# A hybrid decoder layer on one core: the first step's seven products spread over their token blocks, and late token rows in two pairs of rooms

## The chip, the cores and the metric

The kernel runs on one NeuronCore of a Trainium2 chip. The metric is device time in microseconds of one execution; three runs of the kernel before gave a median of 2194.35 us (2194.19 to 2195.32). Engines are named as in the profile: PE is TensorE (PEld its weight loads), DVE is VectorE, ACT is ScalarE, POOL is GpSimd, and SP is SyncE, which issues all loads and stores of this part (SPq is its DMA queue).

## The reference, cut to what matters

One layer: the stream is normalised, projected, sent through dilated window attention and a Mamba-2 scan side by side, and projected back. The change touches only the start of the projection.

```python
u = rms_norm(hid, norm_pre_w)                              # 2048 tokens x 1024
proj = jnp.einsum('bsd,de->bse', u, w_in.astype(u.dtype))  # 1024 x 6672
q, k, v, g_attn, z, xbc, dt_raw = jnp.split(proj, np.cumsum(sizes).tolist(), axis=-1)
```

## The kernel before, in words

**Steps.** The projection goes in 52 steps: 26 pairs of 128 weight columns, first for the early half of the 2048 tokens and then for the late half. Steps 0 to 3 are of kind q, step 4 of kind x. A step makes a 256 x 1024 block of the projection by a Strassen-Winograd scheme: seven products, A11, S2, A12, S3, S1, A22, S4 in this order. Each takes a quarter block of the weights (or a sum of such) against a token block: B11, T2, B21, T3, T1, T4, B22, where T1 = U12 - U11, T3 = U22 - U12, T2 = U22 - T1, T4 = U21 - T2. To keep float32 precision each operand is split in a high part and a low part, and a product is 12 matmuls of 128 x 512 (`dozen`, L1124 to L1126).

**Who does what.** ScalarE makes the high parts of weights (`high`, L676) and of token tiles (`token_high`, L689), and the squares of the rows (`square`, L680 and L683). GpSimd makes four weight sums (L587 to L596) and seven low parts a step (`low`, L603), and at the start some of the token sums. VectorE makes the low parts of token tiles (`token_low`, L867), normalises rows (`normalise`, L858 and L860), and reads the seven products from their banks (`read`, `read_fifth`; L902, L908). ScalarE reads the first product into c1 (`read_first`, L696). A product's bank is one of four, mm0 to mm3, and TensorE waits until an earlier product in it is read. Every queue is written by hand; semaphores count.

**The start.** The early half's rows (eight row tiles of 128 tokens; four lanes j, each with row tiles j and j+4) are loaded, normalised, summed, and turned on TensorE in 28 groups of four 128 x 128 transposes (`turn_rows`, L1177), seven groups a lane. In the kernel before all of B11 and B21 come first, then lane by lane B22, T1, T3, T2, T4. A11 of step 0 runs after the first of these; TensorE then makes the dt projection in two banks (`dt_part`, L1160 and L1161: four times eight small matmuls), and the other six products of step 0 wait for all 28 tiles.

**Late rows.** The late half's rows are normalised and summed in pairs in steps 0 to 3 (`PREP`), by VectorE at the start of the step (`normalise`) and behind its first read (`late_sums`, L889 to L894), in the rooms tok_tile0 and tok_tile1 with the sums in conv_in0 and conv_in1. SyncE stores them to DRAM (`store_rows`, L435), and when they have landed loads the next pair into the same two rooms (`load_x`, L410). Step 4's results are put in conv_in0 and conv_in1, so VectorE waits in step 4 for the last of these stores (`prep_out`, before L1053). Step results of kind q lie in fm0_0 and fm0_1 until `store_fm` (L423) has stored them; the next step's third read (A12, into fm0_0) waits for that (`free_fm`).

## Time and profile before

| what | us |
|---|---|
| median of three runs | 2194.35 |
| the profiled execution | 2193.86 |
| its span | 2192.1 |
| TensorE busy in the span | 2131.7 |
| VectorE busy | 1374.5 |
| GpSimd busy | 1443.0 |
| ScalarE busy | 1039.6 |

TensorE is busy for 97% of the span and its granted clock is full in nearly all slices. Its idle time lies at the start, where rows are turned, and in small waits later. All times in a timeline are from the span's start; a row gives the start, the duration, the engine with line and operation, and in brackets the idle time before it with what ended it.

### The profile page before, as it was taken

What the parts mean: (1) busy time and instruction counts of PE and PEld (TensorE: products, weight loads), DVE (VectorE), ACT (ScalarE), POOL (GpSimd) and SP (SyncE); (2) the same over time, 40 slices, a digit from 0 to 9 for tenths busy, and PEclk for the clock granted to TensorE, in tenths of its full rate; (3) what the DMA queues carried; (4) which work ended last, traced back from release to release, by engine and by line L of the source; (5) the groups of instructions that cost most, each with busy time, mean ns of one, the idle gap of its engine ahead of it and who ended that gap; (6) DMA issues with size and microseconds to landing.
All of it is one profiled execution on the core that took longest, in us unless ns stands there. A gap on an engine that the chain in (4) does not pass through costs nothing.

```text
span 2192.1 us, 34748 instructions
## 1 busy us (share of the span) xinstructions
PE 2131.7 (97%) x12009; PEld 1824.1 (83%) x12009; DVE 1374.5 (63%) x2581; ACT 1039.6 (47%) x2412; POOL 1443.0 (66%) x877
## 2 busy tenths in 40 slices
PE   6999999999999999999999999999997999999998
PEld 4778888888888887888889999999996788888877
DVE  7656666444556665363477777777777866766662
ACT  5334444343433443344357777777775622332231
POOL 5778888777678987777845564655642555655552
PEclk9999999999999999999999999999998899999999
DMA  4552333333623333343375656556547444434431
GB/s 152 198 182 88 111 109 116 115 97 122 224 94 99 96 125 106 109 122 97 115 168 127 155 135 145 120 146 155 135 110 250 153 140 145 139 125 135 135 104 58
DMA packets 261564, 288.23 MB, mean 131 GB/s; under 512 B 78516, under 2 KB 229232, under 8 KB 253328
## 3 DMA queue, kind: packets, MB, share of 16 engines
q1 hardware_dynamic: 260384, 278.68, 43.1%
q0 software_dynamic: 1008, 7.34, 0.8%
q8 instruction: 98, 1.61, 0.3%
q14 instruction: 74, 0.61, 0.1%
HBM read 195.80 MB, written 81.53 MB: 127 GB/s over the span
## 4 chain that ended last, share of the span: by engine, by line
PE 87%; DVE 4%; issue 3%; ACT 3%; DMA 2%; POOL 1%; SPq 0%; DVEq 0%; POOLq 0%; ACTq 0%
PE mm L1124 14%; PE mm L1126 14%; PE mm L1125 14%; PE ps_o L1885 9%; PE ps_t L1872 5%; PE ps_out L2481 5%; PE ps_out L2482 5%; PE ps_out L2488 5%; PE ps_s L1864 4%; PE ps_s L1865 3%; PE ps_y L2523 2%; PE turn L1226 2%; PE ps_state L2513 1%; PE ps_y L2504 1%; DMA tok_tile<-in_x_dram 1%
## 5 line engine op out<-in xcount | busy, mean ns | idle before, releaser
L1124 PE MATMUL mm<-b_hi,w_hi 128*128 128x512 f32 x1456 | 572.3, 393 | 8.3 <-DVE fm L902 6.5
L1126 PE MATMUL mm<-b_hi,w_lo 128*128 128x512 f32 x1456 | 567.9, 390 | 0.0
L1125 PE MATMUL mm<-b_lo,w_hi 128*128 128x512 f32 x1456 | 567.4, 390 | 0.0
L603 POOL TENSOR_TENSOR w_lo<-w_raw,w_hi 128x512 fp32r<-128x512 f32 x208 | 301.3, 1456 | 79.7 <-ACT w_hi L676 72.0
L1124 PEld LDWEIGHTS mm<-b_hi,w_hi 128*128 128x128 f32 x1456 | 273.9, 188 | 66.3 <-issue 10.4
L1126 PEld LDWEIGHTS mm<-b_hi,w_lo 128*128 128x128 f32 x1456 | 273.8, 188 | 57.6
L1125 PEld LDWEIGHTS mm<-b_lo,w_hi 128*128 128x128 f32 x1456 | 274.1, 188 | 55.6
L676 ACT ACTIVATE w_hi<-w_raw 128x512 fp32r<-128x512 f32 x208 | 130.8, 630 | 261.3 <-PE mm L1126 240.8
L1872 PE MATMUL ps_t<-ident_b,probs 128*128 128x128 f32 x1136 | 213.5, 278 | 6.3 <-ACT probs L1797 5.0
L902 DVE SCALAR_TENSOR_TENSOR fm<-mm,u 128x512 f32<-128x512 f32 x120 | 92.3, 769 | 181.9 <-PE mm L1126 181.7
L2481 PE MATMUL ps_out<-wo_hi,mix_hi 128*128 128x512 f32 x480 | 193.9, 404 | 1.3 <-ACT mix_hi L2374 1.3
L603 POOL TENSOR_TENSOR w_lo<-s_two,w_hi 128x512 fp32r<-128x512 f32 x104 | 143.6, 1381 | 73.6 <-ACT w_hi L676 73.6
L2482 PE MATMUL ps_out<-wo_lo,mix_hi 128*128 128x512 f32 x480 | 187.3, 390 | 0.0
L1727 DVE COPY probs_t<-ps_t 128x256 f32<-128x256 f32 (+3 forms) x384 | 172.2, 449 | 5.9 <-PE ps_t L1872 4.6
L1885 PE MATMUL ps_o<-v_cls,probs_t 128*128 128x64 f32 x1280 | 171.6, 265 | 0.0
L676 ACT ACTIVATE w_hi<-s_two 128x512 fp32r<-128x512 f32 x104 | 65.8, 632 | 210.0 <-PE mm L1126 137.1
L1885 PEld LDWEIGHTS ps_o<-v_cls,probs_t 128*128 128x128 f32 x1280 | 163.8, 192 | 0.0
L939 DVE SCALAR_TENSOR_TENSOR fm<-conv_in,taps,fm 128x1024 f32<-128x1024 f32 x72 | 146.2, 2030 | 21.1 <-ACT fm L721 19.4
L1872 PEld LDWEIGHTS ps_t<-ident_b,probs 128*128 128x128 f32 x1136 | 137.4, 141 | 25.8 <-ACT probs L1797 13.3
L1679 DVE CUSTOM_DVE_ANT_0 masked<-ps_s,near_mask 128x256 f32<-128x256 f32 (+1 forms) x256 | 106.4, 416 | 81.8 <-PE ps_s L1865 71.6
L1679 DVE CUSTOM_DVE_ANT_0 masked<-ps_s,class_mask 128x128 f32<-128x128 f32 (+3 forms) x256 | 123.9, 488 | 50.1 <-PE ps_s L1865 40.9
L1797 ACT ACTIVATE probs<-masked,cls_out 128x128 f32<-128x128 f32 (+3 forms) x256 | 141.5, 555 | 19.6 <-DVE cls_out L1679 19.6
(266 smaller groups left out, 4460.9 us busy)
## 6 DMA issues: line engine op xcount, KB each, us to landing
w_raw<-in_w_in_dram SPq DMA_DIRECT2D x52, 1024.0 KB, 5.3
feat<-fm SPq DMA_DIRECT2D x56, 512.0 KB, 5.0
tok<-tok_tile SPq DMA_DIRECT2D x52, 512.0 KB, 3.5
raw_q<-feat SPq DMA_DIRECT2D x32, 512.0 KB, 5.8
raw_k<-feat SPq DMA_DIRECT2D x32, 512.0 KB, 6.4
cum_b<-cum_scratch SPq DMA_DIRECT2D x16, 1024.0 KB, 7.5
cls_nat<-cls_out SPq DMA_DIRECT2D x64, 132.0 KB, 2.7
v_cls<-tok SPq DMA_DIRECT2D x64, 128.0 KB, 4.0
```

Source lines behind the costliest of these rows:

```text
L603: pool.tensor_tensor(wl[o][:, :, :], source(o, n), wh[o][:, :, :].bitcast(F32), ALU.subtract)\
L676: act.activation(wh[o][:, :, :], source(o, n), ACT.Copy).then_inc(hi_made, 1)
L939: dve.scalar_tensor_tensor(out=out, in0=src, scalar=tap, in1=out, op0=ALU.mult, op1=ALU.add)\
L1124: pe.matmul(bank, w_hi[:, k, :], bh[o][:, k, :], start=(opens and k == 0), stop=False)
L1125: pe.matmul(bank, w_hi[:, k, :], bl[o][:, k, :], start=False, stop=False)
L1126: last = pe.matmul(bank, w_lo[:, k, :], bh[o][:, k, :], start=False, stop=(closes and k == KH - 1))
L1679: dve.tensor_tensor_reduce(out=masked[p % RING][:, 0:u.width], in0=ps_s[p % S_BANKS][:, 0:u.width], in1=u.mask, scale=1.0, scalar=3e38, op ...
L1727: copy_probs(dve, pair, p, lambda o, i: dve.tensor_copy(o, i))
L1872: last = pe.transpose(ps_t[p % 2][:, j * P:(j + 1) * P], probs[p % RING][:, j * P:(j + 1) * P], ident[:, :])
L1885: last = pe.matmul(ps_o[u.group % 2][:, (u.s % GROUP) * HEAD_DIM:(u.s % GROUP + 1) * HEAD_DIM], probs_t[p % RING][:, j * P:(j + 1) * P], u ...
L2481: pe.matmul(ps_out[h][:, :], mix_hi[:, kk, :], wo_hi[:, kk, cols_h], start=(kk == 0), stop=False)
L2482: pe.matmul(ps_out[h][:, :], mix_hi[:, kk, :], wo_lo[kk][:, cols_h], start=False, stop=False)
```

## The change

Step 0's seven products get an order of their own (`FIRST_ORDER`: A11, A12, S1, S4, S3, S2, A22), banks of their own (`first_banks`), and each waits only for its own token block (`PARTS_LOW`). The token tiles are turned in another order: B22 and T1 of all lanes, then all T3, all T2, all T4, and the products and the dt matmuls stand between these groups. T2 is made in place in the row's room and not in u2 and u3, which now hold the dt result. SyncE stores the dt result in two halves. GpSimd makes the low parts and sums in the order of the products. VectorE's seven reads of step 0 stand: one before the T2 sums, six behind the last token tile.

The late rows get four rooms in two pairs (tok_tile0 and 1, half_tanh and fm1_1), so that two pairs are loaded in advance. Their squares, normalisations and sums now stand at the end of step 0, 1, 2 and 3 on their engines instead of the start. SyncE stores the rows of pair j one step later in its loop, behind the tile stores of step j.

TensorE, in the start. `turn` is a bank of four transposes, `mm` a product's bank, `b_hi0` a token block's high part, `dt_parts_w` the dt weights. Before, from A11's last matmul to the first dt matmuls:

```order
L1126 MATMUL mm0<-b_hi0,w_lo0 128x512
L1177 MATMUL turn1<-ident,conv_in0 128x128 x4
L1177 MATMUL turn2<-ident,tok_tile0 128x128 x4
L1177 MATMUL turn3<-ident,u2 128x128 x4
L1177 MATMUL turn0<-ident,conv_in0 128x128 x4
L1160 MATMUL mm3<-b_hi0,dt_parts_w 32x512
```

Now, around product S3 (token block 3), behind the last matmul of S4 (token block 6):

```order
L1202 MATMUL mm2<-b_hi6,w_lo6 128x512
L1259 MATMUL turn2<-ident,w_raw1 128x128 x4
L1259 MATMUL turn3<-ident,w_raw1 128x128 x4
L1259 MATMUL turn0<-ident,conv_in0 128x128 x4
L1200 MATMUL mm0<-b_hi3,w_hi3 128x512
```

The products of step 0 now stand between the turned tiles, each behind the tiles of its block.

VectorE, from the end of step 0 into step 1. Before, the late rows (L858 to L894) start step 0's reads (L902):

```order
L867 TENSOR_TENSOR b_lo5<-turn3,b_hi5 128x4x128
L1037 TENSOR_SCALAR taps<-turn0 128x60
L858 RECIPROCAL stat<-stat 128x1
L860 SCALAR_TENSOR_TENSOR tok_tile0<-tok_tile0,stat,fm1_0 128x1024
L858 RECIPROCAL stat<-stat 128x1
L860 SCALAR_TENSOR_TENSOR tok_tile1<-tok_tile1,stat,fm1_0 128x1024
L902 SCALAR_TENSOR_TENSOR u2<-mm1,c1 128x512
L889 TENSOR_TENSOR conv_in0<-tok_tile1,tok_tile0 128x512
```

Now the reads of step 3 (the last two of seven), the last late rows, and the first read of step 4 behind the two fills of conv_in (L1132), before which VectorE waits for the stores of the late rows:

```order
L963 SCALAR_TENSOR_TENSOR fm0_1<-mm2,u3 128x512
L963 SCALAR_TENSOR_TENSOR fm0_0<-mm3,u2 128x512
L912 RECIPROCAL stat<-stat 128x1
L914 SCALAR_TENSOR_TENSOR half_tanh<-half_tanh,stat,fm1_0 128x1024
L912 RECIPROCAL stat<-stat 128x1
L914 SCALAR_TENSOR_TENSOR fm1_1<-fm1_1,stat,fm1_0 128x1024
L944 TENSOR_TENSOR conv_in0<-fm1_1,half_tanh 128x512
L945 TENSOR_TENSOR conv_in1<-fm1_1 128x512
L947 TENSOR_TENSOR conv_in0<-fm1_1,conv_in0 128x512
L949 TENSOR_TENSOR conv_in1<-half_tanh,conv_in0 128x512
L1132 MEMSET conv_in0 128x3
```

Every pair of late rows moved from before a step's second read to behind its last; the fourth pair now stands right before step 4's first read.

SyncE, from the tap rows on. Before:

```order
L485 DMA tap_rows<-in_conv_b_dram 12x128
L410 DMA tok_tile0<-in_x_dram 128x1024
L410 DMA tok_tile1<-in_x_dram 128x1024
L413 DMA w_raw1<-in_w_in_dram 128x8x256
L413 DMA w_raw0<-in_w_in_dram 128x8x256
L435 DMA rows<-tok_tile0 128x1024
```

Now:

```order
L507 DMA tap_rows<-in_conv_b_dram 12x128
L511 DMA dt_scratch<-u2 32x512
L511 DMA dt_scratch<-u3 32x512
L434 DMA w_raw1<-in_w_in_dram 128x8x256
L431 DMA tok_tile0<-in_x_dram 128x1024
L431 DMA tok_tile1<-in_x_dram 128x1024
L431 DMA half_tanh<-in_x_dram 128x1024
L431 DMA fm1_1<-in_x_dram 128x1024
L434 DMA w_raw0<-in_w_in_dram 128x8x256
L434 DMA w_raw1<-in_w_in_dram 128x8x256
L444 DMA feat<-fm0_0 128x1024
L444 DMA feat<-fm0_1 128x1024
```

The weights of step 1 go ahead of the rows, two pairs of rows are loaded, and the stores of the first rows stand behind the weights of step 3 and the tiles of step 0 (the next row is the first `rows` store).

The diff, cut to its core:

```diff
+FIRST_ORDER = (A11, A12, S1, S4, S3, S2, A22)
+FIRST_MADE = (A11, A12, S1, S2, S4, S3, A22)
...
-        u_tok = [conv_in[0][:, 0:HALF], conv_in[1][:, 0:HALF], fm[0][0][:, :], fm[0][1][:, :]]
-        t2_room = [u2, u3]
+        u_tok = [conv_in[0][:, 0:HALF], conv_in[1][:, 0:HALF], half_tanh[:, :], fm1[1][:, :]]
+        late_rooms = [*x_tok, half_tanh[:, :], fm1[1][:, :]]
...
+        dt_banks = (mm[2], mm[0])
+        first_banks = {A11: mm[0], A12: mm[1], S1: mm[3], S4: mm[2], S3: mm[0], S2: mm[1], A22: mm[1]}
...
-        START_PARTS += [(o, j) for j in range(LANES) for o in (B22, T1, T3, T2, T4)]
+        START_PARTS += [(o, j) for j in range(LANES) for o in (B22, T1)]
+        START_PARTS += [(o, j) for o in (T3, T2, T4) for j in range(LANES)]
+        PART_AT = {part: r for r, part in enumerate(START_PARTS)}
         GROUP_AT = 2 * LANES
+        SUMS_AT = 4 * LANES
...
+        PARTS_LOW = {A11: 2 * LANES, A12: 2 * LANES, S1: 4 * LANES, S4: 4 * LANES, S3: 5 * LANES, S2: 6 * LANES, A22: START}
...
+            sp.wait_ge(u_turned, PART_AT[T2, LANES - 1] + 1)
+            sp.wait_ge(sums_dve, 2 * LANES)
+            load_w(1)
             for i in range(HT, HT + 2):
-                sp.wait_ge(u_turned, GROUP_AT + 5 * (i - HT + 1))
                 load_x(i)
             sp.wait_ge(u_turned, START)
-            load_w(1)
+            for i in range(HT + 2, HT + 4):
+                load_x(i)
 
             for s in steps:
                 n = s.n
                 last, last2 = (steps[n - 1] if n else None), (steps[n - 2] if n > 1 else None)
...
-                    j = PREP[n]
+                if n - 1 in PREP:
+                    j = PREP[n - 1]
                     store_rows(j)
-                    if j + 1 < LANES:
+                    if j + 2 < LANES:
                         sp.wait_ge(prep_out, 64 * (j + 1))
                         for i in range(2):
-                            load_x(HT + 2 * (j + 1) + i)
+                            load_x(HT + 2 * (j + 2) + i)
                 if n == TURN - 2:
                     for b in range(2):
                         sp.wait_ge(tok_out[b], 16 * turns0)
...
+            low(A11, 0)
+            sum_one(0)
+            low(A12, 0)
+            token_sum(T1, 0)
+            token_sum(T1, 1)
+            low(S1, 0)
+            token_sum(T1, 2)
             pool.wait_ge(dt_hi_made, 1)
             pool.tensor_tensor(dt_w[:, :, SSM_HEADS:2 * SSM_HEADS], dt_raw[:, :, :],
                                dt_w[:, :, 0:SSM_HEADS].bitcast(F32), ALU.subtract).then_inc(dt_lo_made, 1)
-            low(1, 0)
+            sum_two(0)
+            token_sum(T1, 3)
+            for j in range(LANES):
+                token_sum(T3, j)
+            low(S2, 0)
             last_sum(0)
-            token_sums(1)
-            low(2, 0)
-            low(3, 0)
-            token_sums(2)
-            low(4, 0)
-            token_sums(3)
-            low(5, 0)
-            low(6, 0)
+            low(S4, 0)
+            sum_three(0)
+            low(S3, 0)
+            low(A22, 0)
+            low(A11, 1)
             for n in range(1, STEPS):
-                sums(n)
+                sum_one(n)
+                sum_two(n)
+                sum_three(n)
                 for o in range(PRODUCTS):
-                    low(o, n)
+                    if n > 1 or o != A11:
...
-            high(4, 0)
+            act.wait_ge(dt_in, 16)
+            act.activation(dt_w[:, :, 0:SSM_HEADS], dt_raw[:, :, :], ACT.Copy).then_inc(dt_hi_made, 1)
             for j in range(LANES):
-                for r in range(GROUP_AT + 5 * j, GROUP_AT + 5 * j + 5):
+                for r in range(GROUP_AT + 2 * j, GROUP_AT + 2 * j + 2):
                     token_high(r, START_PARTS[r])
                 if j == 0:
-                    high(5, 0)
-                    high(6, 0)
+                    high(S1, 0)
+                if j == 1:
                     read_first(steps[0])
-            read_dt_early()
+                if j == 2:
+                    high(S2, 0)
+                    read_dt_early(0)
+            for i, o in enumerate((T3, T2, T4)):
+                for r in range(SUMS_AT + LANES * i, SUMS_AT + LANES * (i + 1)):
+                    token_high(r, START_PARTS[r])
+                if o == T3:
+                    high(S4, 0)
+                    high(S3, 0)
+                    read_dt_early(1)
+                    high(A22, 0)
 
             for s in steps:
                 n = s.n
-                if n in PREP:
-                    for half in range(2):
-                        square(HT + 2 * PREP[n] + half)
+                if n == 0:
+                    high(0, 1)
+                    late_squares(0)
                 conv = conv_behind(n)
                 if conv:
                     first_tap(*conv)
                 if n:
                     read_first(s)
-                high(0, n + 1)
+                if n:
+                    high(0, n + 1)
                 for part in due(n, 0):
                     collect(*part)
                 reload(n, 0)
@@ -846,6 +898,8 @@
                 high(5, n + 1)
                 high(6, n + 1)
                 reload(n, 6)
+                if n:
+                    late_squares(n)
                 if n == DT_STEP:
                     read_dt_late()
                 if s.gz:
...
             for j in range(LANES):
-                token_sums(j)
                 if j < 2:
                     normalise(j + 6)
-                for r in range(GROUP_AT + 5 * j, GROUP_AT + 5 * j + 5):
+                for r in range(GROUP_AT + 2 * j, GROUP_AT + 2 * j + 2):
                     token_low(r, START_PARTS[r])
+            dve.wait_ge(act_read, 1)
+            read(steps[0], A12, put(steps[0], 0, 0), c1[:, :])
+            for i, then in enumerate((T2, T4, None)):
+                for j in range(LANES):
+                    if then is not None:
+                        token_sum(then, j)
+                    r = SUMS_AT + LANES * i + j
+                    token_low(r, START_PARTS[r])
+            dve.wait_ge(dt_stored, 32)
+            read(steps[0], S2, u2[:, :], c1[:, :])
+            dve.wait_ge(dve_read, 2)
+            read(steps[0], S3, u3[:, :], u2[:, :])
+            dve.wait_ge(dve_read, 3)
+            read(steps[0], S1, put(steps[0], 1, 1), u3[:, :])
+            read_fifth(steps[0])
+            read(steps[0], A22, put(steps[0], 1, 0), u3[:, :])
+            dve.wait_ge(dve_read, 5)
+            read(steps[0], S4, put(steps[0], 0, 1), u2[:, :])
...
-                if n in PREP:
-                    for half in range(2):
-                        normalise(HT + 2 * PREP[n] + half)
+                if n == 0:
+                    dve.wait_ge(u_turned, START)
+                    late_rows(0)
+                    continue
...
@@ -1114,6 +1188,8 @@
                 dve.wait_ge(dve_read, READS * n + 5)
                 read(s, S4, put(s, 0, 1), u2[:, :])
                 reload(n, 6)
+                if n in PREP:
+                    late_rows(n)
...
@@ -1129,21 +1205,27 @@
             def multiply(s, o):
 
                 n = s.n
-                pe.wait_ge(lo_made, PRODUCTS * n + o + 1)
+                pe.wait_ge(lo_made, made_at(o, n))
                 if n == 0:
-                    pe.wait_ge(u_lo_made, 2 * LANES if o == 0 else START)
+                    pe.wait_ge(u_lo_made, PARTS_LOW[o])
                 if n == TURN:
                     pe.wait_ge(u_lo_made, START + LANES * (o + 1))
-                if o == A11 and n:
-                    pe.wait_ge(dve_read, READS * (n - 1) + 3)
-                elif o == S2 and n:
+                if n == 0:
+                    if o == S4:
+                        pe.wait_ge(dt_read, 1)
+                    elif o == S3:
+                        pe.wait_ge(dt_read, 2)
+                    elif o == S2:
+                        pe.wait_ge(dve_read, 1)
+                    elif o == A22:
...
@@ -1231,29 +1313,43 @@
             for r in range(GROUP_AT):
                 early_rows(r)
             for j in range(LANES):
-                for r in range(GROUP_AT + 5 * j, GROUP_AT + 5 * j + 5):
+                for r in range(GROUP_AT + 2 * j, GROUP_AT + 2 * j + 2):
                     early_rows(r)
-                    if r == GROUP_AT:
-                        multiply(steps[0], 0)
                 if j == 0:
+                    multiply(steps[0], A11)
+                elif j == 1:
+                    multiply(steps[0], A12)
+                elif j == 2:
                     pe.wait_ge(dt_lo_made, 1)
                     dt_part(dt_banks[0], 0, B11, opens=True)
-                elif j == 1:
                     dt_part(dt_banks[0], 1, B21, closes=True).then_inc(dt_product, 1)
-                elif j == 2:
-                    dt_part(dt_banks[1], 0, B11, opens=True)
-            pe.wait_ge(u_lo_made, START)
-            dt_part(dt_banks[1], 0, T1)
-            dt_part(dt_banks[1], 1, B22, closes=True).then_inc(dt_product, 1)
+            for i in range(3):
+                for j in range(LANES):
+                    early_rows(SUMS_AT + LANES * i + j)
+                    if i == 0 and j == 0:
+                        pe.wait_ge(act_read, 1)
+                        dt_part(dt_banks[1], 0, B11, opens=True)
+                    elif i == 0 and j == 1:
+                        multiply(steps[0], S1)
+                    elif i == 0 and j == 3:
+                        pe.wait_ge(u_lo_made, 4 * LANES)
+                        dt_part(dt_banks[1], 0, T1)
+                        dt_part(dt_banks[1], 1, B22, closes=True).then_inc(dt_product, 1)
+                    elif i == 1 and j == 1:
+                        multiply(steps[0], S4)
+                    elif i == 2 and j == 0:
+                        multiply(steps[0], S3)
+                    elif i == 2 and j == 2:
+                        multiply(steps[0], S2)
+            multiply(steps[0], A22)
             pe.wait_ge(taps_in, 32)
```

## Rows read from the trace of the kernel before

**Rows 1.** The page: busy time of the engines, and the chain's shares by engine

```profile
PE 2131.7 (97%) x12009; PEld 1824.1 (83%) x12009; DVE 1374.5 (63%) x2581; ACT 1039.6 (47%) x2412; POOL 1443.0 (66%) x877
...
PE 87%; DVE 4%; issue 3%; ACT 3%; DMA 2%; POOL 1%; SPq 0%; DVEq 0%; POOLq 0%; ACTq 0%
```

**Rows 2.** Timeline of TensorE, 0 to 75 us: start, duration, line, tiles, [idle before]

```profile
21.28 0.76 PE L1124 MATMUL mm<-b_hi,w_hi 128*128 128x512 f32 x1 [0.18 <-DVE b_lo L867]
...
26.11 0.41 PE L1126 MATMUL mm<-b_hi,w_lo 128*128 128x512 f32 x1
...
37.23 1.09 PE L1177 MATMUL turn<-ident,conv_in 128*128 128x128 f32 x4 [3.92 <-DVE b_lo L867]
...
46.41 0.60 PE L1177 MATMUL turn<-ident,w_raw 128*128 128x128 f32 x4
46.84 0.60 PE L1177 MATMUL turn<-ident,fm 128*128 128x128 f32 x4
...
50.90 0.41 PE L1160 MATMUL mm<-b_hi,dt_parts_w 128*32 128x512 f32 x1 [1.67 <-DVE b_lo L867]
...
54.87 0.50 PE L1124 MATMUL mm<-b_hi,w_hi 128*128 128x512 f32 x1
...
68.38 0.39 PE L1126 MATMUL mm<-b_hi,w_lo 128*128 128x512 f32 x1
69.50 0.47 PE L1124 MATMUL mm<-b_hi,w_hi 128*128 128x512 f32 x1 [0.73 <-DVE fm L902]
```

**Rows 3.** The same, 80 to 150 us: the last products of steps 1 to 3

```profile
90.36 0.47 PE L1124 MATMUL mm<-b_hi,w_hi 128*128 128x512 f32 x1 [1.53 <-DVE fm L902]
...
113.00 0.47 PE L1124 MATMUL mm<-b_hi,w_hi 128*128 128x512 f32 x1 [2.76 <-DVE fm L902]
...
133.82 0.47 PE L1124 MATMUL mm<-b_hi,w_hi 128*128 128x512 f32 x1 [1.53 <-DVE fm L902]
```

**Rows 4.** Timeline of VectorE: splits, late rows of steps 0 and 3, step 4

```profile
28.10 3.07 DVE L867 TENSOR_TENSOR b_lo<-turn,b_hi 128x512 fp32r<-128x512 f32 x5
...
57.25 0.16 DVE L858 RECIPROCAL stat<-stat 128x1 f32<-128x1 f32 x1 [2.05 <-ACT stat L683]
...
67.09 1.66 DVE L894 TENSOR_TENSOR conv_in<-tok_tile,conv_in 128x512 f32<-128x512 f32 x1
...
123.40 0.16 DVE L858 RECIPROCAL stat<-stat 128x1 f32<-128x1 f32 x1 [6.63 <-ACT stat L683]
...
140.72 0.07 DVE L1053 MEMSET conv_in<- 128x3 f32 x2 [3.13 <-DMA rows<-conv_in]
...
155.94 0.69 DVE L902 SCALAR_TENSOR_TENSOR conv_in<-mm,u 128x512 f32<-128x512 f32 x1 [2.10 <-PE mm L1126]
```

**Rows 5.** DMA to landing: weight loads (74 to 90 us), then stores of tiles

```profile
w_raw<-in_w_in_dram SPq DMA_DIRECT2D x1, 1024.0 KB, 8.3
...
DMA to landing us min/median/max: 4.7/8.8/9.7
```

**Rows 6.** Timeline of GpSimd: a weight sum, and two low parts beside late rows

```profile
15.27 2.36 POOL L589 TENSOR_TENSOR s_two<-s_one,w_raw 128x512 f32<-128x512 f32 x1
...
64.89 3.31 POOL L603 TENSOR_TENSOR w_lo<-w_raw,w_hi 128x512 fp32r<-128x512 f32 x2
```

**Rows 7.** Timeline of SyncE's DMA queue, steps 0, 1 and 3

```profile
68.78 0.82 SPq L435 DMA_DIRECT2D rows<-tok_tile  x2
...
74.71 0.81 SPq L410 DMA_DIRECT2D tok_tile<-in_x_dram  x2
75.56 0.43 SPq L413 DMA_DIRECT2D w_raw<-in_w_in_dram  x1
76.04 1.47 SPq L423 DMA_DIRECT2D feat<-fm  x2
...
133.10 0.80 SPq L435 DMA_DIRECT2D rows<-tok_tile  x2
```

**Rows 8.** Timeline of ScalarE: squares, and a high part behind step 3

```profile
121.89 1.06 ACT L680 ACTIVATE half_tanh<-tok_tile 128x1024 f32<-128x1024 f32 x1 [5.20 <-DMA tok_tile<-in_x_dram]
...
136.88 0.63 ACT L676 ACTIVATE w_hi<-s_two 128x512 fp32r<-128x512 f32 x1 [3.86 <-PE mm L1126]
```

**Rows 9.** Windows: stretch, length, busy time of PE, PEld, DVE, ACT, POOL, granted clock, DMA

```profile
30.00:40.00 10.00, 6.08 (x32) 3.94 (x30) 9.82 (x12) 4.39 (x9) 9.84 (x7) 0.82 0.25 70
```

More of the change, by code:

```diff
@@ L336, in lane @@
         def lane(i):
-            return i % LANES if i < HT else i % 2
+            return i % LANES
         def x_room(i):
-            return x_rooms[lane(i)]
+            return (x_rooms if i < HT else late_rooms)[lane(i)]
         def stage_count(r):
@@ L431, in store_rows @@
                 sp.wait_ge(sums_late, 4 * (j + 1))
-                for i, (src, width) in enumerate(((x_tok[0], 2), (x_tok[1][:, BANK:HALF], 1), (conv_in[0][:, 0:HALF], 2),
+                x_one, x_two = (x_room(HT + 2 * j + half) for half in range(2))
+                for i, (src, width) in enumerate(((x_one, 2), (x_two[:, BANK:HALF], 1), (conv_in[0][:, 0:HALF], 2),
                                                   (conv_in[1][:, 0:HALF], 2))):
@@ L616, in gpsimd, with token_sum @@
-            sums(0)
-            low(0, 0)
-            token_sums(0)
+            def token_sum(o, j):
+                if o == T1:
+                    pool.wait_ge(normed, j + LANES + 1)
+                    pool.wait_ge(u_turned, PART_AT[B11, j] + 1)
+                    pool.tensor_tensor(u_tok[j][:, 0:BANK], x_room(j + LANES)[:, 0:BANK], u_tok[j][:, 0:BANK],
+                                       ALU.subtract).then_inc(sums_pool, 1)
+                else:
+                    pool.wait_ge(sums_pool, POOL_SUMS[T1, j])
+                    pool.tensor_tensor(x_room(j + LANES)[:, 0:BANK], x_room(j + LANES)[:, BANK:HALF],
+                                       x_room(j + LANES)[:, 0:BANK], ALU.subtract).then_inc(sums_pool, 1)
@@ L679, in square @@
                 act.wait_ge(rows_in[lane(i)], x_count(i))
-                act.activation(squares[:, :], x_room(i), ACT.Square, accum_out=sum_sq[:, i:i + 1])\
+                squares = u_tok[i] if i < LANES else early_squares if i < HT else conv_in[i % 2][:, 0:HALF]
+                act.activation(squares, x_room(i), ACT.Square, accum_out=sum_sq[:, i:i + 1])\
                    .then_inc(squared, 1)
@@ L684, in square, with late_squares @@
                                scale=1.0 / D_MODEL).then_inc(rooted, 1)
+            def late_squares(n):
+                if n in PREP:
+                    act.wait_ge(prep_out, 64 * PREP[n])
+                    for half in range(2):
+                        square(HT + 2 * PREP[n] + half)
             def token_high(r, part):
@@ L747, in reload, with read_dt_early @@
                         token_high(START + op * LANES + j, (op, j))
-            def read_dt_early():
-                for tb, bank in enumerate(dt_banks):
-                    act.wait_ge(dt_product, tb + 1)
-                    act.activation(dt_early_out[0:2 * SSM_HEADS, block_cols(tb)], bank[0:2 * SSM_HEADS, :], ACT.Copy)\
-                       .then_inc(dt_read, 1)
+            def read_dt_early(tb):
+                act.wait_ge(dt_product, tb + 1)
+                act.activation(dt_early_out[tb], dt_banks[tb][0:2 * SSM_HEADS, :], ACT.Copy).then_inc(dt_read, 1)
             def read_dt_late():
@@ L894, in late_sums, with late_rows @@
                 dve.tensor_tensor(t4, u21, t2, ALU.subtract).then_inc(sums_late, 1)
+            def late_rows(n):
+                for half in range(2):
+                    normalise(HT + 2 * PREP[n] + half)
+                late_sums(PREP[n])
             def read(s, o, out, more):
-                dve.wait_ge(product, PRODUCTS * s.n + o + 1)
+                dve.wait_ge(product, product_at(o, s.n))
                 seen = bank(s, o)[:, :]
@@ L905, in read_fifth @@
             def read_fifth(s):
-                dve.wait_ge(product, PRODUCTS * s.n + S1 + 1)
+                dve.wait_ge(product, product_at(S1, s.n))
                 dve.scalar_tensor_tensor(out=u2[:, :], in0=bank(s, S1)[:, :], scalar=s.scale, in1=u2[:, :],
@@ L1253, in tensor @@
                 n = s.n
-                for o in range(PRODUCTS):
-                    if n or o:
-                        multiply(s, o)
+                for o in range(PRODUCTS if n else 0):
+                    multiply(s, o)
                     for part in due(n, o):
```

126 lines of the change are left out of this document (59 added, 67 removed).

## The prediction

> **What bounds the kernel now.** I read the page's busy shares first and then its chain: TensorE is busy 97% of the span and carries 87% of the chain that ends last [rows 1]. So a change pays only where TensorE waits. The list of waits, cut to the first 150 us, holds nearly all of TensorE's waits in the part that the diff touches, so I then went through its timeline. The seven products of a weight step are twelve matmuls each: five products in a row start at 54.87 and their 60th matmul starts at 68.38 [rows 2], 0.229 us apart, so a product is 2.73 us and a step without waits 19.1 us.
>
> Before, six of step 0's products wait until all 28 token tiles are turned and split. The first product runs at 21.28 to 26.3, and the other six begin at 54.87 [rows 2]. Between them TensorE waits for VectorE, longest 3.92 us before 37.23. The steps then end 2.8 us after the last product's start: step 0 at 72.3 (from 69.50 [rows 2]), step 1 at 93.2, step 2 at 115.8, step 3 at 136.6 [rows 3], step 4 at about 155.9, when VectorE reads its last product [rows 4]. In steps 0 to 3 that last product waited 0.73, 1.53, 2.76 and 1.53 us for a read that stood on VectorE behind the late token rows' sums. After step 4 the first-150-us pattern is over and TensorE runs on; whatever step 4's end shifts by, the end of the kernel shifts by.
>
> **Part 1: step 0 spread over the token tiles.** Nothing is removed from TensorE; its work moves into its waits. Up to 21.1 us all engines have the same work. Then GpSimd makes T1 of lane 1 only when the sixth row tile is normalised (23.4), and TensorE does B22 and T1 of lane 0 before A11, so A11 starts at 23.5, not 21.3. At the slow rate of these first products, (26.11 - 21.28)/11 = 0.44 us a matmul [rows 2], it ends at 28.6. From there TensorE has 18 groups of four transposes at 0.44 (46.84 - 46.41), five products at 2.73, and the 32 small dt matmuls, 3.75 per sixteen (50.90 to 54.87 holds sixteen and a transpose of 0.2) [rows 2]: 7.9 + 13.7 + 7.5 = 29.1, plus 1.5 for waits: 59.2.
>
> Is VectorE in time? A split of a tile is 0.60 us (five in 3.07) [rows 4]. Until 39.1 it waits for tiles; then it has a read, eight sums and twelve splits, 21 x 0.6 = 12.6 us, and some of its sums stand behind a GpSimd sum. That is 52 to 57 against TensorE's 59.2, so TensorE sets the pace, except at the end. The last product, A22, takes S2's bank and waits until S2 is read, and that read stands behind the last split: 59.2 + 0.6 (ScalarE's high part) + 0.65 + 0.65 + 0.15 = 61.25. A22 ends at 64.0, and with the tap transpose step 1 starts at 64.25: **8.05 us earlier** than 72.3. Step 1's weights are asked for at about 54.5, when the fourth T4 sum is made; with the 8.3 us that a weight load took [rows 5] they land at 62.8 at the latest, and high and low part of A11 are ready at 64.7, so this costs 0 to 0.5 us; I take 0. SyncE's two dt stores, new ahead of that load, wait for dt halves that TensorE ends at 47.5 and are out of its way; S2's read waits for both of them, issued at 49.3 and there by 59.0 even at 9.7 us [rows 5], ahead of 60.4.
>
> **Part 2: late rows at the end of a step.** VectorE and GpSimd get in each other's way: GpSimd's sum of 15.27 took 2.36 us, two low parts beside the late rows 1.65 each [rows 6]. The late rows' chain on VectorE (two normalisations, four sums) was 57.25 to 68.75, less a read of 0.6: 10.9 us [rows 4]. It now starts behind step 0's last read, at about 65.8, and ends at 76.7. GpSimd makes step 1's sums from 61.9 and its low S2 by 66.95, but the next five low parts and sums run beside that chain: A12's low at 71.4, A22's at 76.4. So A12 waits from 69.7 to 71.45, a loss of **1.7 us**.
>
> **Part 3: tile stores and step 1.** Step 1's A12 read on VectorE writes fm0_0, so it waits until step 0's two tiles are stored. Before, this wait was over when the read came. Now VectorE is free at 77.5, but SyncE issues the load of step 3's weights only after the sixth low part (76.5), then the tile stores at 77.0. Before, stores of such tiles landed 4.7 to 9.7 us after their issue, 8.8 in the median [rows 5]; in these steps two row loads, a third of 3 MB, were issued ahead of weights and stores [rows 7]. Without them a third of 8.8 would go if nothing of it were fixed; I take half of that third off, 7.4: 77.0 + 7.4 = 84.4, the bounds being 81.7 (4.7) and 86.7 (9.7). The read is done at 85.2, the last product S4 may start at 85.3 instead of 82.4: **2.9 us lost**, and step 1 ends at 88.0.
>
> This term rests on an order in the queue. The Trainium skill's page "DMA: Bandwidth & Descriptors", section "Queues, rings and completion order", says that on each DMA engine the descriptors of one issuing engine's ring are consumed in ring order. By that rule the stores stand behind the weight load, which speaks against this change; the trace agrees as far as a median of 8.8 against a shortest of 4.7 us goes. If they could pass it, this loss would be 0, which is the faster rival below.
>
> **Part 4: steps 2 and 3.** ScalarE squares the next rows behind its last high part and into the sums' room, so it waits for the stores of the sums too. Those are behind the tile stores: about 89.5, against 88.8 when ScalarE is free (0.2 us after the product's end, then 0.5: it started at 136.88 for a product that ended at 136.6 [rows 8]). The first reciprocal follows the squares' start by 1.5 (121.89 to 123.40 [rows 4, 8]), then come 10.9, then S2's read 0.8: 102.8. A22, five products in, asks for it at 88.0 + 13.65 = 101.65: **1.15 lost**, end 108.2. Step 3: 108.2 + 0.8 + 1.5 + 10.9 + 0.9 = 122.3 against 121.85: **0.45 lost**, end 127.75. The waits of before in these steps (those of [rows 3]) are gone.
>
> **Part 5: step 4.** Here is the large loss. The last late rows were summed inside step 3; now they are summed inside step 4, whose tiles go to conv_in, where the sums lie. VectorE waits for their store before it reads S2. Before, the store was issued at 133.10 [rows 7] and VectorE went on at 140.72, 7.6 us later [rows 4], which cost nothing: TensorE has no wait there [rows 4]. In step 0 SyncE's next row loads, which wait for the same stores, followed after 5.9 us (68.78 to 74.71 [rows 7]). I take the middle, 6.8, between these two ends. Now: 127.75 + 0.8 + 1.5 + 10.9 = 140.9, stored at 147.7, S2 read at 148.6, A22 at 148.7 against 127.75 + 13.65 = 141.4: **7.3 us lost**. End of step 4: 148.7 + 5.45 = 154.15, against 155.9.
>
> **The sum.** Step 0 ends 8.05 earlier; steps 1 to 3 took 64.3 before and take 57.3 + 1.7 + 2.9 + 1.15 + 0.45 = 63.5 now (0.8 won); step 4 takes 26.4, not 19.3 (7.1 lost). Gain: 8.05 + 0.8 - 7.1 = 1.7 us. The profiled execution took 2193.86 us around its span of 2192.1; this makes it 2192.2, and for the median of 2194.35, 0.5 above it, **2192.6 us**. About 0.2% (4.4 us) is what a measurement of this kernel can tell from no change.
>
> **Rivals.**
> - *The tile stores are early.* If they land by 81.7, after the shortest 4.7 us [rows 5], S4 of step 1 doesn't wait (2.9 back), the sums' stores are early too (0.8), and a store of 5.9 us in step 4 gives 0.9 more: 2188.0. For it: 5.9 was seen. Against it: 1 MB of weights lies in the queue ahead of 1 MB of stores.
> - *A loop of rows.* Stores of sums at 7.6 us each time: round by round 7.6 + 1.5 + 10.9 = 20.0 us, more than a step's 19.1, so steps 2 to 4 end at the pace of the loop: the fourth sums at 141.9, A22 of step 4 at 150.5, 1.8 us later: 2194.4. For it: 7.6 is one of the two cases. Against it: 5.9 is the other.
> - *TensorE stays slow.* Slower than before. Its matmuls ran at 0.44 us until 26.11 and again from 37.23, behind a wait of 3.92 us, until about 43 [rows 2]; the granted clock of 30 to 40 us was 0.82, between the levels of 1.2 and 2.4 GHz [rows 9]. If the 1.3 us wait before T1 of lane 0 and the sums' waits keep it at the lower level from 28.6 until 43, 7.2 us of work are left over: step 0 ends 7.2 us later, and little hides it: 2199.8. It decides from 1.7 us, or 3.4 us at the slow level. Against it: nothing in the new order leaves TensorE idle for over 1.5 us there. The skill's page "TensorE: Matmul & The Clock Gate", section "HAM oscillation", names idle time between bursts as what lowers the clock; by it too this rival needs a gap that I don't find.
> - *The change doesn't do what it says.* VectorE could set the pace of the first 60 us after all: if each of its eight sums waited for a whole GpSimd operation, it would be at 59.5 where I have 57, and step 0 would end as before only with 8 us more. Little chance.
>
> **How the numbers follow.** My case 0.50, early stores 0.25, loop 0.13, slow clock 0.10, nothing done 0.02. Faster by over 0.2%: 0.25. Slower by over 0.2%: 0.12. Within: 0.63. The range goes from the early stores, 2187.6, to the loop with another late store or a bit of the clock, 2197.0.
>
> **What would show it.** Right: A22 of step 0 starts near 61 behind a read on VectorE; step 1 starts near 64; its S4 waits some 3 us, and VectorE's read before it for the stores of fm; step 4's A22 waits 5 to 9 us while VectorE waits for the stores of conv_in; no wait of TensorE over 0.5 us between 28 and 59. Wrong: S4 of step 1 without a wait, a clock below 1.00 after 30 us, or step 4 without its wait, which would make it 7 us faster than I say.

## The result, and the profile after

| | before | changed |
|---|---|---|
| median, 20 runs each | 2194.09 us | 2197.48 us (2194.01 to 2198.80) |
| span of the profiled execution | 2192.1 | 2196.0 |
| last read of step 4 | 155.94 [rows 4] | 159.38 |

The ratio is 1.0015 (95% interval 1.0008 to 1.0021): 3.4 us slower. I had forecast 2192.6, 1.7 us faster, and my range ended at 2197.0: sign and range were wrong. VectorE's last read of step 4 comes 3.4 us later than before, and the two profiled spans differ by 3.9, so nearly all of the difference lies in the first 160 us.

Every wait of TensorE over 0.5 us from 28 to 160 us is in this list (its timeline after, the rows that answer to [rows 2, 3]):

```profile
60.96 0.49 PE L1200 MATMUL mm<-b_hi,w_hi 128*128 128x512 f32 x1 [2.10 <-DVE u L963]
...
85.45 0.76 PE L1200 MATMUL mm<-b_hi,w_hi 128*128 128x512 f32 x1 [3.14 <-DVE fm L963]
...
104.29 0.47 PE L1200 MATMUL mm<-b_hi,w_hi 128*128 128x512 f32 x1 [0.79 <-DVE u L963]
...
124.40 0.47 PE L1200 MATMUL mm<-b_hi,w_hi 128*128 128x512 f32 x1 [0.79 <-DVE u L963]
...
150.73 0.77 PE L1200 MATMUL mm<-b_hi,w_hi 128*128 128x512 f32 x1 [7.00 <-DVE u L963]
151.29 0.63 PE L1201 MATMUL mm<-b_lo,w_hi 128*128 128x512 f32 x1
151.72 0.63 PE L1202 MATMUL mm<-b_hi,w_lo 128*128 128x512 f32 x1
152.14 0.63 PE L1200 MATMUL mm<-b_hi,w_hi 128*128 128x512 f32 x1
...
156.84 0.40 PE L1202 MATMUL mm<-b_hi,w_lo 128*128 128x512 f32 x1
157.07 0.39 PE L1200 MATMUL mm<-b_hi,w_hi 128*128 128x512 f32 x1
```

These five places are among those that I had named, and the sizes are near: 2.10 us (forecast 2.0), 3.14 (2.9), 0.79 and 0.79 (1.15 and 0.45), 7.00 (7.3). The sixth, 1.7 us for GpSimd in step 1, did not come. Now look at the starts behind the last wait. The first distance is 0.56 us, then come 13 of 0.43 us up to 156.84, and from there on 0.23 us: 14 slow matmuls. The windows (columns as in [rows 9]) show it as the clock, behind the first wait, the second and the last:

```profile
61.00:64.00 3.00, 3.00 (x8) 2.37 (x9) 1.82 (x3) 2.47 (x6) 2.92 (x4) 0.54 1.02 399
...
86.00:90.00 4.00, 4.00 (x14) 3.15 (x13) 1.82 (x3) 0.02 (x1) 4.00 (x4) 0.68 0.54 215
...
150.00:153.00 3.00, 2.27 (x6) 1.84 (x7) 2.97 (x5) 0.00 (x0) 0.00 (x0) 0.50 0.00 0
153.00:156.00 3.00, 3.00 (x9) 2.35 (x8) 0.10 (x1) 0.00 (x0) 0.00 (x0) 0.50 0.03 5
156.00:159.00 3.00, 3.00 (x13) 2.46 (x12) 0.69 (x1) 0.63 (x1) 1.29 (x1) 0.86 0.00 0
```

TensorE is "busy" for all of 153 to 156 us, and the window counts 9 matmuls; the same window of a run at full clock, shown below, counts 15. A granted clock of 0.50 is 1.2 GHz. Busy time hides this cost: one sees it in the distance of starts, or in the clock. Counted by distances of starts, 8 matmuls are slow behind 60.96, 7 behind 85.45 and 14 behind 150.73. Against the same number at full pace that is 1.6 + 1.5 + 2.85 = 5.95 us. (The expectations below count 9 and 8 behind the first two, 1.8 and 1.6 us, one matmul too many each.) Behind the waits of 0.79 us none is slow.

Why the waits are there. VectorE after, around steps 1 and 4, and SyncE's queue:

```profile
84.61 0.69 DVE L963 SCALAR_TENSOR_TENSOR fm<-mm,c 128x512 f32<-128x512 f32 x1 [6.08 <-DMA feat<-fm]
...
142.10 1.67 DVE L949 TENSOR_TENSOR conv_in<-half_tanh,conv_in 128x512 f32<-128x512 f32 x1
149.74 0.07 DVE L1132 MEMSET conv_in<- 128x3 f32 x2 [5.97 <-DMA rows<-conv_in]
...
159.38 0.69 DVE L963 SCALAR_TENSOR_TENSOR conv_in<-mm,u 128x512 f32<-128x512 f32 x1 [2.47 <-PE mm L1202]
```

```profile
59.73 16.35 SPq L434 DMA_DIRECT2D w_raw<-in_w_in_dram  x2
76.13 1.05 SPq L444 DMA_DIRECT2D feat<-fm  x2
77.95 1.03 SPq L457 DMA_DIRECT2D rows<-tok_tile  x2
```

Step 4's first read waits for the stores of the fourth sums (5.97 us; before 3.13 [rows 4]). Step 1's third read waits 6.08 us for step 0's tiles, whose stores are issued at 76.13 although VectorE had read the last product by 66.9. The second issue of the first row is the weights for step 3, near 76: SyncE had waited since 60 for step 1's low parts.

One more term shows in VectorE's timeline, the late rows behind step 1:

```profile
92.02 0.17 DVE L912 RECIPROCAL stat<-stat 128x1 f32<-128x1 f32 x1 [1.32 <-ACT stat L721]
...
101.88 1.67 DVE L949 TENSOR_TENSOR conv_in<-half_tanh,conv_in 128x512 f32<-128x512 f32 x1
```

From the first reciprocal to the end of the last sum they take 11.5 us (92.02 to 103.55), and again 11.5 behind steps 2 and 3 (112.13 to 123.66, 132.24 to 143.77). I had 10.9.

### The profile page after: what moved, and what is told of

The parts are those of the page before. It is cut to its first block, busy times and chain, and to the rows that moved or that the text cites. A ratio compares the mean times of both kernels' runs of the same rounds, so it can differ in the third digit from the quotient of the medians.

```text
span 2196.0 us, 34651 instructions
## 1 busy us (share of the span) xinstructions
PE 2133.5 (97%) x12009; PEld 1825.6 (83%) x12009; DVE 1377.9 (63%) x2581; ACT 1039.1 (47%) x2412; POOL 1445.0 (66%) x877
## 4 chain that ended last, share of the span: by engine, by line
PE 87%; issue 4%; DVE 3%; ACT 2%; POOL 2%; DMA 1%; SPq 0%; DVEq 0%; POOLq 0%; ACTq 0%
PE mm L1200 14%; PE mm L1202 14%; PE mm L1201 14%; PE ps_o L1981 9%; PE ps_t L1968 5%; PE ps_out L2577 5%; PE ps_out L2578 5%; PE ps_out L2584 5%; PE ps_s L1960 4%; PE ps_s L1961 3%; PE ps_y L2619 3%; PE turn L1308 2%; PE ps_state L2609 1%; PE ps_y L2600 1%; POOL w_lo L630 1%
## 5 line engine op out<-in xcount | busy, mean ns | idle before, releaser
L630 POOL TENSOR_TENSOR w_lo<-w_raw,w_hi 128x512 fp32r<-128x512 f32 x208 | 306.0, 1479 | 94.7 <-ACT w_hi L713 94.7
```

Of the source, the lines that this page charges most:

```text
L630: pool.tensor_tensor(wl[o][:, :, :], source(o, n), wh[o][:, :, :].bitcast(F32), ALU.subtract)\
```

## The experiments

**The three waits, one at a time.** First the sums of the fourth pair in the free rooms tok_tile, so that step 4 finds conv_in free:

```diff
+        def sum_rooms(j):
+            return x_tok if j == LANES - 1 else [c[:, 0:HALF] for c in conv_in]
...
-                    dve.wait_ge(prep_out, 64 * LANES)
+                    dve.wait_ge(prep_out, 64 * (LANES - 1))
```

> The fourth pair's sums lie in tok_tile0 and tok_tile1, not in conv_in0 and conv_in1, so VectorE needn't wait in step 4 for their stores. Theory: the change loses its gain in step 4, by TensorE's wait of 7.0 us and by the slow matmuls behind it (14 at 0.43 us, 2.85 us over the fast ones); of the wait 0.8 us stays, as in steps 2 and 3 (the late rows themselves). 9.1 us faster than the changed kernel: 2188.4, ratio to before 0.9974. Rival, the wait alone costs: 6.2 us, 2191.3. Rival, the wait only moves to step 5, where fm1 is written: 2195 or more.

Measured: 2189.18 us, 0.9979 (0.9970 to 0.9988); 8.3 us below the changed kernel, for a wait that shrank by 6.0. The rest, some 2.3, is about what the slow matmuls cost, which are gone: TensorE's timeline shows in step 4 only

```profile
145.21 0.47 PE L1206 MATMUL mm<-b_hi,w_hi 128*128 128x512 f32 x1 [0.96 <-DVE u L969]
```

Second, SyncE stores step 0's tiles before it waits for step 1's low parts:

```diff
+                if n == 1:
+                    sp.wait_ge(dve_read, READS * n)
+                    for b in range(2):
+                        store_fm(last, b)
                 sp.wait_ge(lo_made, PRODUCTS * n + (6 if n else PRODUCTS))
```

> SyncE stores step 0's two tiles at once when step 0 is read, ahead of its wait for step 1's low parts and of the load of step 3's weights. Theory: S4 of step 1 waits 3.1 us for these stores and runs its first 8 matmuls slow (1.6 us); both go: 4.7 us, 2192.8. Rival, wait alone: 3.1 us, 2194.4. Rival, VectorE is late there anyhow for another reason: no change, 2197.5.

Measured: 2192.20 us, 0.9991 (0.9982 to 1.0000). The stores are issued at 68.19, S4's wait of 3.14 is gone, step 2's is 0.40, step 4's 6.02: 5.3 us back, where waits shrank by 3.14 and 0.98 in steps 1 and 4 and by 0.4 each in steps 2 and 3, and 1.5 us of slow matmuls went: 6.4. In this execution step 0's A22 started 1.3 us later than in the changed kernel's (62.26 against 60.96), since its first product began 0.9 us later and took 0.3 us longer. The interval of the ratio to the kernel before touches 1.

Third, A22 of step 0 gets a bank of its own (turn1), and S2 moves behind the last tile:

```diff
+        first_banks[A22] = turn[1]
...
-                    elif o == A22:
-                        pe.wait_ge(dve_read, 2)
...
-                    elif i == 2 and j == 2:
+                    elif i == 2 and j == 3:
                         multiply(steps[0], S2)
```

> A22 of step 0 goes to a bank of its own (turn1), so it doesn't wait for S2's read, and S2 stands behind the last turned tile. Theory: A22's wait of 2.1 us and its 9 slow matmuls (1.8 us) go, step 1 starts 3.9 us earlier, but the weights of step 1 land as before and SyncE stores step 0's tiles as late as before, so it is given back in step 1: 0 to 1.5 us faster, 2196 to 2197.5. Rival, the gain stays: 3.9 us, 2193.6.

Measured: 2195.58 us, 1.0006 (0.9997 to 1.0015). The wait at 60.96 is gone, and TensorE meets step 1's second product before GpSimd has its low part, 3.62 us with 7 slow matmuls behind it. Of the 3.9 us that I had put on step 0's wait, 1.9 are left: half was handed on, and the gain is 0.4 us more than my expectation allowed.

**All three together:**

> The three edits together. Theory: step 1 ends 5.7 us earlier (it is then bound by GpSimd's low parts of step 1, A12 near 70.5 us), step 4's wait is gone (9.1): 14.8 us faster than the changed kernel, 2182.7, ratio to before 0.9948. Rival, the waits' idle time alone counts: 9.3 us and a little for A22, 2187. Rival, sums of late rows stored in time set the pace: no better than the first kernel of this set, 2188.

Measured: 2185.30 us (5 runs), 0.9958 (0.9945 to 0.9970), 2.6 us above my figure. The wait for GpSimd is left, and step 1 pays the clock behind it:

```profile
68.58 0.80 PE L1211 MATMUL mm<-b_hi,w_hi 128*128 128x512 f32 x1 [3.81 <-POOL w_lo L639]
```

**Is the clock a cost of its own?** The wait is kept and filled with work that nobody reads; A22 still waits for the same read. The matmuls are extra, the outputs are the same:

```diff
+            FILL = {(4, A22): 29}
...
+                for i in range(FILL.get((n, o), 0)):
+                    pe.matmul(turn[1][:, :], bh[0][:, 0, 0:P], bh[0][:, 0, :], start=True, stop=True)
                 pe.wait_ge(lo_made, made_at(o, n))
```

> The changed kernel with 29 matmuls of 128x512 added ahead of step 4's A22, on parts already in place and into a bank that nothing reads: about 29 x 0.23 = 6.6 us of work inside its wait of 7.00 us; A22 itself still waits for the same read. My account (a wait costs its idle time and the matmuls at 0.43 us behind it, because the granted clock falls): A22 starts where it did, its neighbours run at 0.23 us, 14 matmuls x 0.20 = 2.85 us come back: 2194.6 us, ratio to before 1.0003. Rival (the idle time alone makes the loss, and the 0.43 us come from something else that A22 meets there, such as its operands): nothing comes back, 2197.5, ratio 1.0015, with the slow matmuls still behind 150.7.

Measured: 2194.48 us (11 runs), 1.0005 (0.9996 to 1.0015): 3.0 us below the changed kernel, by 29 added matmuls. In the traces the last read of step 4 is 2.84 us sooner (156.54 against 159.38). TensorE's timeline, and the window behind it:

```profile
143.56 6.74 PE L1211 MATMUL turn<-b_hi 128*128 128x512 f32 x29
150.74 0.47 PE L1200 MATMUL mm<-b_hi,w_hi 128*128 128x512 f32 x1 [0.44 <-DVE u L963]
151.04 0.40 PE L1201 MATMUL mm<-b_lo,w_hi 128*128 128x512 f32 x1
```

```profile
153.00:156.00 3.00, 3.00 (x15) 2.49 (x14) 0.80 (x2) 0.63 (x1) 1.29 (x1) 1.00 0.02 5
```

A22 starts at 150.74, as before to 0.01 us, for the same reason. Only the clock differs, 1.00 against 0.50. This is the run that shows the cause: behind a wait TensorE's matmuls are slow because TensorE stood idle, and not because of what they read.

The same in three waits (`FILL` of 8 matmuls ahead of step 0's A22, 13 ahead of step 1's S4, 29 ahead of step 4's A22):

> The same filling in the three waits over 2 us of steps 0 to 4: 8 matmuls ahead of step 0's A22 (wait 2.10 us), 13 ahead of step 1's S4 (3.14 us), 29 ahead of step 4's A22 (7.00 us). My account: 1.8 + 1.6 + 2.85 = 6.25 us come back, less up to 0.8 us where a shorter step 0 meets GpSimd's low parts of step 1: 2191.2 to 2192.0, ratio 0.9988. Rival (idle time alone): 2197.5, ratio 1.0015. Second rival (a wait of 2.10 us is too short to matter and its slow matmuls come from contention of the early loads): only 1.6 + 2.85 come back, 2193.0.

Measured: 2193.78 us (11 runs), 0.9998 (0.9989 to 1.0007), 3.7 us below the changed kernel; my interval of 2191.2 to 2192.0 was missed. No matmul is slow from 58 to 160 us, but only the filling in step 4 shows at the end: step 4's last read is at 156.77, against 156.54 with step 4 filled alone and 159.38 without filling. The 0.7 us between the two filled kernels' medians lies inside their spread. What the other two fillings gave back is lost again in step 1, where TensorE now waits for GpSimd:

```profile
69.26 0.50 PE L1200 MATMUL mm<-b_hi,w_hi 128*128 128x512 f32 x1 [2.10 <-POOL w_lo L630]
...
73.18 0.50 PE L1200 MATMUL mm<-b_hi,w_hi 128*128 128x512 f32 x1 [0.86 <-POOL w_lo L630]
```

That is 2.96 us, which I had put at 0.8 at most. Only part of it comes from step 0 ending 1.5 us sooner. In this execution step 1's weights also landed late, as ScalarE's timeline shows:

```profile
61.10 0.63 ACT L713 ACTIVATE w_hi<-w_raw 128x512 fp32r<-128x512 f32 x1 [1.57 <-DMA w_raw<-in_w_in_dram]
```

GpSimd's first low part of step 1 starts at 61.81, in the changed kernel at 60.08, though the load was issued at 54.18 and 54.08. All that hangs on GpSimd's low parts is late with it: the tile stores are issued at 78.68, S4 of step 1 starts at 87.76 (85.45 in the changed kernel), and step 4's A22 at 150.96 (150.73). What the fillings in steps 0 and 1 are worth with the weights on time, no run shows.

**Is it the order or the wait on SyncE?** The two stores go ahead of the weights, but behind the wait for the low parts:

```diff
                 sp.wait_ge(lo_made, PRODUCTS * n + (6 if n else PRODUCTS))
+                if n == 1:
+                    sp.wait_ge(dve_read, READS * n)
+                    for b in range(2):
+                        store_fm(last, b)
                 if n + 2 < STEPS:
                     load_w(n + 2)
```

(The expectation names the wait and the weights by the wrong step: it is step 1's sixth low part, and w for step 3, a load of 1 MB and not 2.)

> The changed kernel, with step 0's two tile stores put ahead of the load of w for step 2 on SyncE's queue, but still behind SyncE's wait for step 0's last low part. Queue order as the cause (the stores stand behind the load's 2 MB in the queue): the stores land by 75 us, step 1's S4 no longer waits 3.14 us and its slow matmuls go, 3.14 + 1.6 less what moves into the waits of steps 2 to 4: 2192.2 to 2193.0, ratio 0.9993, as where the wait for the low parts was passed too (2192.2). Rival (the late issue behind the wait for the low parts is the cause): S4's wait stays above 2 us and the time at 2196.5 to 2197.5.

Measured: 2198.17 us, 1.0020 (1.0011 to 1.0029); no better than the changed kernel. Both of my cases fail. The order is enough to clear S4 of step 1, as the first case says: the stores are issued at 76.03, as late as in the changed kernel (76.13), but VectorE's read behind them comes at 80.71 and not at 84.61. Yet step 2 waits 4.37 us instead of 0.79, and the clock falls there:

```profile
103.03 0.77 PE L1204 MATMUL mm<-b_hi,w_hi 128*128 128x512 f32 x1 [4.37 <-DVE u L967]
...
152.35 0.77 PE L1204 MATMUL mm<-b_hi,w_hi 128*128 128x512 f32 x1 [7.01 <-DVE u L967]
```

Why: ScalarE may square the next rows only when the sums of the rows before are stored, and these stores now land later. Its timeline in step 1:

```profile
90.31 1.06 ACT L722 ACTIVATE conv_in<-half_tanh 128x1024 f32<-128x1024 f32 x1 [3.66 <-DMA rows<-conv_in]
```

In the changed kernel the squares start at 90.52, behind the last product of step 1. Here step 1 ends 4.8 us sooner (last read 85.18 against 90.00), but the squares start only 0.2 us sooner, VectorE's late rows end at 102.2 against 103.5, and A22 of step 2 starts at 103.03 against 104.29. This is the loop of rows of the rivals, at work in step 2: an earlier end of a step only lengthens the next wait. Early tile stores pay when the row stores land sooner too, as in the second experiment: there SyncE's next row loads, which wait for these stores, are issued at 86.73, here at 90.30 (88.99 in the changed kernel).

**The wait for GpSimd.** With all three edits, in step 1 the third weight sum goes behind the low part of S2:

```diff
                 sum_two(n)
-                sum_three(n)
+                if n > 1:
+                    sum_three(n)
...
                     if o == S2:
+                        if n == 1:
+                            sum_three(n)
                         last_sum(n)
```

> All three edits together (2185.3 us, ratio 0.9958), and in step 1 GpSimd's third sum (2.24 us at 64.08) moved behind the low part of S2. The low part of S2 then starts near 64.9 instead of 66.28 and is made 1.4 us sooner, so the wait of 3.81 us at 68.58 becomes 2.4 and 1.4 us come back: 2183.9, ratio 0.9952. If the slow matmuls behind the wait (6 at 0.43 us) go too: 2182.7. Rival: the third sum is then late for S3, whose high and low parts start from it, and the wait turns up there: 2185.3 or more.

Measured: 2184.58 us, 0.9959 (0.9946 to 0.9972). The wait of 3.81 becomes 1.65 + 2.56, longer in sum: GpSimd is the bound here, and the order of its work only splits the wait. 0.7 us below the kernel with three edits is within the spread of five runs, and in the traces the last read of step 4 is 0.5 us later (147.12 against 146.58).

Then the same kernel with both waits filled (`FILL` of 6 ahead of S2 and 11 ahead of A12):

> The kernel with the third sum of step 1 behind the low part of S2 (2184.6 us), with 6 matmuls of 128x512 added ahead of step 1's S2 (wait 1.65 us) and 11 ahead of its A12 (wait 2.56 us), on parts already in place and into a bank that nothing reads. My account (slow matmuls behind a wait are a cost of their own): the 7 matmuls at 0.43 us behind 72.34 us run at 0.23 us, 1.3 us come back: 2183.3, ratio 0.9953. Rival (GpSimd's pace, or the tile stores, set the end of step 1, so that faster matmuls only wait longer at the next place): 2184.6, ratio 0.9959, with a new wait in step 1 or 2.

Measured: 2186.12 us, 0.9964 (0.9951 to 0.9976), 1.5 us above the one without filling; the rival was right, though by the two ratios alone the kernels are not told apart. The slow matmuls of step 1 are gone and it ends 1.4 us sooner (last read 86.37 against 87.77), but ScalarE's squares then wait 1.83 us for the stores of the sums and start at 88.81 against 88.29, so VectorE's rows free step 2's bank at the same time. TensorE's timeline without and with the filling:

```profile
101.96 0.47 PE L1214 MATMUL mm<-b_hi,w_hi 128*128 128x512 f32 x1 [0.70 <-DVE u L977]
```

```profile
101.98 0.47 PE L1214 MATMUL mm<-b_hi,w_hi 128*128 128x512 f32 x1 [2.13 <-DVE u L977]
```

Behind the longer wait 8 matmuls run at 0.43 us (clock 0.63 from 102 to 105), so that VectorE's last read of step 2 is at 109.42 instead of 107.76, and that of step 4 at 149.81 instead of 147.12. What the filling gave back was lost again, one wait on.

**Two edits of three**, without the bank for A22:

> The changed kernel with two of the three edits: the fourth sums outside conv_in, and step 0's tiles stored early; A22 of step 0 stays in its bank and keeps its wait of 2.10 us. If the edits add up and A22's own bank is worth nothing once the others are in (alone it moved its gain into a wait for GpSimd in step 1): 2197.5 - 8.3 - 5.3 = 2183.9 us, ratio 0.9954, with no wait over 1 us from 65 to 160 us. Rival (A22's own bank keeps the 1.9 us that it gave alone, so leaving it out costs them): 2187.2 us, ratio 0.9969.

Measured: 2183.54 us (5 runs), 0.9950 (0.9937 to 0.9964): 10.6 us below the kernel before. It is the lowest median here, but its interval overlaps those of the other kernels with both edits, so it is not shown to be faster than they are. The figure agrees with the sum of the two edits, and that is in part luck: in the trace waits of 1.21 and 1.80 us are left in steps 1 and 2, where I expected none over 1, and against them step 0's A22 starts 1.0 us sooner (59.92) and has no slow matmul behind its wait of 2.10 us. No gain of the third edit beside the other two is shown.

## Why the prediction was wrong

1. *Parts 1, 3 and 5: a wait costs its idle time.* This is the step that failed. The lengths of these waits were right within 0.3 us; what stands behind them was costed at full clock, so a term was put at nothing. The runs show 1.6 us of slow matmuls behind the first wait, 1.5 behind the second and 2.85 behind the third. The third was tested by itself: filled, the same wait costs 3.0 us less. The trace of before had the case in [rows 2]: 3.92 us of idle, then transposes of 1.09 us that later take 0.60, and I used it for one rival only.
2. *The rival "TensorE stays slow"* was the right mechanism at the wrong place. I looked for it between 28.6 and 43 us, where nothing was slow, and did not ask it of the three waits that my own parts made. The page "TensorE: Matmul & The Clock Gate" of the Trainium skill, section "HAM oscillation", names idle time between bursts as what lowers the clock; I cited it against the rival, and it spoke against my sum. The waits of 3.14 and 7.00 us agree with it. The last section has waits of over 2 us behind which nothing was slow.
3. *Part 2: 1.7 us wait of step 1 for GpSimd.* It did not come. The low part of A12 was ready at 70.0 (forecast 71.4), and TensorE asked for it at 71.3 (forecast 69.7): step 1 began 1.4 us late, behind step 0's slow matmuls.
4. *Parts 2 to 5: the late rows' 10.9 us.* They took 11.5. The figure came from step 0 of the kernel before, where the first of the four sums took 1.18 us (VectorE, 62.48); behind steps 1 to 3 of the changed kernel it took 1.67. VectorE's rows stand on the path to A22 in steps 2, 3 and 4, so 0.6 us is missing three times.
5. *Part 4's waits* (1.15 + 0.45, measured 0.79 + 0.79) held. The squares behind step 1 did not wait for the stores (0.7 us less than forecast), and the stores of the fourth sums took 6.0 us, not 6.8.

The sum, by starts: S4 of step 1 starts at 85.45, forecast 85.3, so what went wrong up to there cancels, by luck: step 0's slow matmuls against the wait for GpSimd that did not come. From there to the last read of step 4 (159.38, forecast 154.15) 5.2 us are added: 1.5 + 2.85 of slow matmuls, 1.8 by the late rows, less 0.7 and 0.8 of point 5, and some 0.6 in small differences. Less the 1.7 us of forecast gain, that is 3.5, where 3.4 were measured. So the slow matmuls are the largest part of the error, but not all of it. Step 4's part is shown by experiment (f1), that of step 1 and the late rows' part only by timelines. The change has two halves, step 0's products spread over the tiles and the late rows moved; neither was undone by itself, so what each is worth stays open.

## What to carry to other kernels

Cost a wait of TensorE as its idle time plus the matmuls at half clock behind it: here 0.43 instead of 0.23 us each, 7 of them behind 3.14 us of idle and 14 behind 7.00, but also 14 behind 4.37 (the run with the store order changed) and 11 behind 7.01 in the same run. The number does not follow the length of the wait; 1.3 to 2.9 us is the range of these runs. When an edit brings work forward, list every wait that it creates and ask the clock of each, and then ask what stands at a fixed time behind it, a loop through DRAM or an engine with no slack: there a gain only becomes a longer wait. A trace tells both, by the distance of starts and by the start time that does not move.

## What the runs showed of the hardware

- Between 2 and 3 us of idle it went both ways. Step 0's A22 waited 2.10 us in six kernels whose TensorE instructions are the same up to there. In five of them (the changed kernel, the first two experiments, the one with step 4 filled, the one with the store order changed) 7 to 9 slow matmuls follow; in the kernel with two edits none does. TensorE's timeline and windows there:

```profile
59.92 0.47 PE L1210 MATMUL mm<-b_hi,w_hi 128*128 128x512 f32 x1 [2.10 <-DVE u L973]
```

```profile
60.00:63.00 3.00, 3.00 (x13) 2.20 (x13) 1.85 (x4) 2.50 (x6) 2.92 (x4) 1.00 1.01 381
```

  The wait of 2.10 us for GpSimd with three waits filled had none either, nor had one of 2.29 us in the third experiment; one of 2.13 us had eight and one of 2.56 us seven. In the kernel before, the wait of 2.76 us of [rows 3] had none. The window from its end:

```profile
113.00:116.00 3.00, 3.00 (x13) 2.52 (x14) 2.34 (x4) 0.00 (x0) 2.90 (x3) 1.00 0.98 388
```

  Every wait of 3.1 us or more that was not filled, in these traces up to 160 us, was followed by slow ones, and none of 1.8 us or less from 50 us on was. Whether one program goes both ways from one execution to the next, and so spreads by 1.6 us, no run shows: a profile sees one execution of each.
- The slow matmuls do not begin with the wait's end each time: behind 60.96 the first distance is still full, behind 101.98 the first three.
- The first product of step 0, near 23 us, runs slow at its start in every trace, for 4 to 11 distances of starts (4 in the kernel with two edits, 9 in the changed kernel, 11 in the second experiment), so that its twelve starts take 3.6, 4.5 and 4.8 us. From its last matmul to step 0's A22 it is 33.4 to 33.6 us in the six kernels above, so this alone shifts all that follows by up to 1.2 us. Here the clock column reads 1.00 although starts are 0.43 us apart: early in these traces only the distance of starts tells.
